# Hand-ordered pair attentions, halved first loads, weight splits moved, and the last expert's scatter in fp32

## What was changed

The first four slots are loaded and split in halves; x comes in a half, a half and a whole tile, the second tile behind four slots. The head parameters are loaded later. Fourteen matmuls of zeros precede the first turn. The pair attentions of `pe_ab` and `pe_c` are written out by hand, with parts of the second tile's output projection, or of the q and k projections, between pairs; ACT's and DVE's orders in C follow the same list, and the splits of the late slots move. In `dve_ffn` the rows of tile 1 are formed ahead of late splits. The last expert's result is scattered with single fp32 matmuls from `y`, without its high and low parts; its additions move into `dve_rows`. The memory attention's output parts are reordered too.

```diff
+    def round_half(self, name, half):
+
+        p = self.p
+        i, t = self.slot[name], self.turned[name]
+        cols = slice(half * SLOT // 2, (half + 1) * SLOT // 2)
+        p.act.wait_ge(*self.landed[i][half].at(name, ("lower", "upper")[half]))
+        p.nc.scalar.activation(p.part_hi[t][i][:, cols], p.raw[t][i][:, cols], ACT.Copy).then_inc(*self.rounded.step((name, half)))
...
+def pe_four_halves(p, slot, out, hi, lo, kh, start, stop):
+
+    pe = p.pe
+    for half in range(2):
+        pe.wait_ge(*p.ring.split.at(slot, half))
+        w_hi, w_lo = p.ring.parts(slot)
+        for k in range(2 * half, 2 * half + 2):
+            kk = kh * 4 + k
+            mm = product(p.nc, out, hi[:, kk, 0:P], lo[:, kk, 0:P],
+                         w_hi[:, k * 512:(k + 1) * 512], w_lo[:, k * 512:(k + 1) * 512],
+                         start=(start and k == 0), stop=(stop and k == 3))
+    return mm
...
+def pe_first_rows(p, n, bank, name, between=None):
+
+    for kh in range(2):
+        p.pe.wait_ge(*p.v.at("x", 0, kh))
+        mm = pe_four_halves(p, (0, n + kh), p.bank[bank][:, :], p.x_hi, p.x_lo, kh, kh == 0, kh == 1)
+        if kh == 0 and between is not None:
+            between()
+    mm.then_inc(*p.t.step((name, 0, n, 0)))
...
+def pe_out_heads(p, st, n, half, kks, hi, lo):
+
+    for kk in kks:
+        slot = (st, n + 2 * (kk // 4) + half)
+        w_hi, w_lo = p.ring.ready(slot)
+        cols = slice(kk % 4 * 512, (kk % 4 + 1) * 512)
+        mm = product(p.nc, p.bank[2 + half][:, :], hi[:, kk, P:2 * P], lo[:, kk, P:2 * P], w_hi[:, cols], w_lo[:, cols],
+                     start=(kk == 0), stop=(kk == KT - 1))
+    if kks[-1] == KT - 1:
+        mm.then_inc(*p.t.step(("used", slot), ("acc", st, 1, half)))
+
+
+def pe_out_rest(p, st, n, first, hi, lo):
+
+    pe_out_part(p, st, n + 1, 0, 1, 0, hi, lo, last=True)
+    for half in range(2):
+        pe_out_part(p, st, n + 2 + half, 0, half, 1, hi, lo, last=False)
+    p.pe.wait_ge(*p.small_landed[st + 1].at("mem"))
+    for b in range(4):
+        pe_turn_block(p, p.mem_row[:, b // 2, b % 2 * 512:(b % 2 + 1) * 512], 4 + b, "mem_turned", st + 1, b)
+    for half in range(2):
+        pe_out_heads(p, st, n, half, range(first, KT), hi, lo)
...
 def pe_start(p):
+    p.pe.wait_ge(*p.g.at("warm"))
+    for _ in range(14):
+        p.nc.tensor.matmul(p.bank[7][:, 0:P], p.cols[:, :], p.cols[:, :], start=True, stop=True, skip_group_check=True)
     p.pe.wait_ge(*p.identity_landed.at("identity"))
-    for n in range(4):
-        p.pe.wait_ge(*p.x_landed[n // 2].at("x"))
-        pe_turn_block(p, p.rows[:, n // 2, n % 2 * 512:(n % 2 + 1) * 512], n, "rows_turned", -1, n)
+    for half in range(2):
+        p.pe.wait_ge(*p.x_landed[half].at("x"))
+        pe_turn_block(p, p.rows[:, 0, half * 512:(half + 1) * 512], half, "rows_turned", -1, half)
...
+            pe.wait_ge(*p.x_landed[2].at("x"))
+            pe_turn_block(p, p.rows[:, 1, half * 512:(half + 1) * 512], 2 + half, "rows_turned", -1, 2 + half)
+
+    if st:
+        pe_rows_block(p, st, 0, 0, 4, p.x_hi, p.x_lo, "u", x=True)
+        pe_rows_block(p, st, 2, 0, 5, p.x_hi, p.x_lo, "vg", between=lambda: second_rows(0))
...
@@ pe_ab
+    scores(0)
+    pe_meanwhile(p, 7, 7)
+    scores(1)
+    pe_meanwhile(p, 7, 7)
+    scores(2)
+    turn(0)
+    two((4, 5))
+    scores(3)
+    weigh(0)
+    turn(1)
+    two((0, 1))
+    scores(4)
+    weigh(1)
+    turn(2)
+    two((2, 3))
+    scores(5)
+    weigh(2)
+    turn(3)
+    pe.wait_ge(*p.s.at("heads_turned", st, 1, 2))
+    second_out(0, 0, 2)
+    scores(6)
+    weigh(3)
+    turn(4)
+    pe.wait_ge(*p.s.at("heads_turned", st, 1, 3))
+    second_out(1, 0, 2)
+    scores(7)
+    weigh(4)
+    turn(5)
+    second_out(0, 2, 4)
+    weigh(5)
+    turn(6)
+    second_out(1, 2, 4)
+    weigh(6)
+    turn(7)
+    weigh(7)
+    pe.wait_ge(*p.v.at("cat_parts", st, PAIRS[6][-1]))
+    pe_out_part(p, st, 6, 0, 0, 0, g["cat_hi"], g["cat_lo"], last=True)
+    pe.wait_ge(*p.v.at("cat_parts", st, PAIRS[7][-1]))
+    pe_out_rest(p, st, 6, 4, g["cat_hi"], g["cat_lo"])
...
@@ pe_c
+    free("kT", 0, 0)
+    project(q0[0])
+    scores(0)
+    project(q0[1])
+    scores(1)
+    project(q0[2], q0[3])
+    turn(0)
+    scores(2)
+    free("kT", 0, 1)
+    project(k0[0])
+    weigh(0)
+    turn(1)
+    project(k0[1])
+    scores(3)
+    weigh(1)
+    turn(2)
+    project(k0[2], k0[3])
+    weigh(2)
+    turn(3)
+    free("qT", 1, 0)
+    project(q1[0])
+    scores(4)
+    project(q1[1])
+    weigh(3)
+    project(q1[2])
+    scores(5)
+    project(q1[3])
+    turn(4)
+    free("kT", 1, 0)
+    project(k1[0])
+    weigh(4)
+    turn(5)
+    project(k1[1], k1[2], k1[3])
+    weigh(5)
+    free("qT", 1, 1)
+    second_out(0, 0, 2)
+    scores(6)
+    second_out(0, 2, 4)
+    scores(7)
+    free("kT", 1, 1)
+    second_out(1, 0, 4)
+    turn(6)
+    second_out(0, 4, 6)
+    weigh(6)
+    turn(7)
+    second_out(1, 4, 6)
+    weigh(7)
+    pe.wait_ge(*p.v.at("cat_parts", st, PAIRS[6][-1]))
+    pe_out_part(p, st, 12, 0, 0, 0, g["cat_hi"], g["cat_lo"], last=True)
+    pe.wait_ge(*p.v.at("cat_parts", st, PAIRS[7][-1]))
+    pe_out_rest(p, st, 12, 6, g["cat_hi"], g["cat_lo"])
...
@@ pe_experts and the last scatter
+def pe_scatter_last(p, e):
+
+    pe, nc = p.pe, p.nc
+    pe.wait_ge(*p.s.at("pickT", e))
+    pe.wait_ge(*p.s.at("y_four", e, 1))
+    pe.wait_ge(*p.v.at("y_four", e))
+    pe.wait_ge(*p.s.at("y_pair", e))
+    for tt in range(TT):
+        for half in range(2):
+            if half:
+                pe.wait_ge(*p.v.at("y_pair", e))
+            nc.tensor.matmul(p.bank[SCATTER_BANK[tt, half]][:, :], p.pickT[0:SLOTS, tt, :].bitcast(F32),
+                             p.y[:, half * 512:(half + 1) * 512], start=True, stop=True, skip_group_check=True).then_inc(
+                *p.t.step(("scattered", e, half, tt)))
...
-    pe_meanwhile(p, 4, 9)
-    pe_scatter(p, count - 1, count)
+    pe_meanwhile(p, 4, 2)
+    pe_scatter_last(p, count - 1)
...
@@ dve_norm, dve_ffn, dve_experts
-        dve.wait_ge(*p.g.at("rstd", st, tt))
+    dve.wait_ge(*p.g.at("rstd", st, tt))
+    for half in range(2):
+        cols = slice(half * 512, (half + 1) * 512)
+        x = p.rows[:, tt, cols]
         dve.wait_ge(*p.v.at("centred", st, tt, half))
...
+            after = 0 if p.stages[st + 1][0].startswith("ffn") else 1
+            p.ring.subtract(*late[:after])
+            dve_rows(p, st, 1)
+            p.ring.subtract(*late[after:])
+        else:
+            p.ring.subtract(*late)
+    if final:
+        dve_rows(p, st, 1)
 
...
-    y_low(count - 1)
-    add(count - 1, (0,))
-    if following is not None:
-        dve_rows(p, st, 0)
-    add(count - 1, (1,))
+    if following is None:
+        for tt in range(TT):
+            for half in range(2):
+                dve_add(p, count - 1, tt, half)
 
...
@@ the first loads and splits
     names = p.ring.names
     eye = CONST["identity"][1]
-    x = lambda tt: nc.sync.dma_start(p.rows[:, tt, :], args["x"][0, tt * P:(tt + 1) * P, :]).then_inc(*p.x_landed[tt].step(("x",)))
-    x(0)
+    x = args["x"]
+    p.ring.in_halves(names[0:AHEAD])
     nc.sync.dma_start(p.consts[:, 0:eye], args["consts"][:, 0:eye]).then_inc(*p.identity_landed.step(("identity",)))
-    p.ring.fetch(names[0])
-    x(1)
+    for half in range(2):
+        cols = slice(half * 512, (half + 1) * 512)
+        nc.sync.dma_start(p.rows[:, 0, cols], x[0, 0:P, cols]).then_inc(*p.x_landed[half].step(("x",)))
+        if half == 0:
+            p.ring.fetch(names[0])
     p.ring.fetch(*names[1:4])
+    nc.sync.dma_start(p.rows[:, 1, :], x[0, P:2 * P, :]).then_inc(*p.x_landed[2].step(("x",)))
     nc.sync.dma_start(p.consts[:, eye:], args["consts"][:, eye:]).then_inc(*p.const_landed.step(("consts",)))
...
-    pe_meanwhile(p, 4, 16)
+    pe_meanwhile(p, 4, 8)
     pe_turn_rows(p, moe, 0, (0,))
     pe_meanwhile(p, 4, 3)
     pe_turn_rows(p, moe, 0, (1,))
-    pe_meanwhile(p, 4, 4)
     tensor_program(p, behind)
 
...
     dve_experts(p, moe, N_EXP, following=moe + 1)
+    dve_rows(p, moe, 0)
     dve_x(p, moe + 1, 0)
     dve_rows(p, moe, 1)
     vector_program(p, behind)
```

More of the change, by code:

```diff
@@ L154, in __init__ @@
         self.landed = self.landings("landed")
[L155 removed]
+        self.x_landed = [self.steps(f"x_landed{tt}", 16) for tt in range(3)]
         self.identity_landed = self.steps("identity_landed", 16)
@@ L567, in subtract, with in_halves, subtract_half @@
                                       ALU.subtract).then_inc(*self.split.step((name,)))
+    def in_halves(self, names):
+        for name in names:
+            (_, src), = self.load[name]
+            self.load[name] = [("lower", src[:, 0:2, :]), ("upper", src[:, 2:4, :])]
+    def round_half(self, name, half):
[4 more added lines that the diff above has]
+        p.nc.scalar.activation(p.part_hi[t][i][:, cols], p.raw[t][i][:, cols], ACT.Copy).then_inc(*self.rounded.step((name, half)))
+    def subtract_half(self, name, half):
```

(183 more changed lines are left out.)

73 lines of the change are left out of this document (26 added, 47 removed).

## The program it belongs to

```python
for i in range(DEPTH):                      # DEPTH = 2
    x = layer_norm_2(ALPHA * x + 0.5 * swiglu_2(x, ...), ...)
    y = mixer_ab(x, ...) if i % 2 == 0 else mixer_c(x, ...)   # 16 heads of 64 each
    x = layer_norm_2(ALPHA * x + y, ...)
    x = layer_norm_2(ALPHA * x + memory_attn(x, mem, ...), ...)
    x = layer_norm_2(ALPHA * x + 0.5 * swiglu_2(x, ...), ...)
```

## The kernel as it stood

| what | value |
|---|---|
| time, median of 3 | 2575.17 us (2572.96 to 2576.72) |
| the profiled execution: its own time; its span | 2571.12 us; 2569.9 us |
| PE (TensorE) busy | 2513.0 us, 98% |
| DVE busy; ACT (ScalarE) busy | 1050.9 us, 41%; 820.9 us, 32% |
| DMA moved | 641.51 MB, mean 250 GB/s |
| chain of work that ended last | PE 92%, DVE 5%, ACT 1%, issue 1% |
| PE waiting for normalised rows (DVE L1843) | 8.3 us in 11 waits |
| PE waiting for softmax results (DVE L2077, L2075) | 5.1 us in 4 waits, 2.9 us in 2 |
| PE waiting for ACT pT L1512 (turned probabilities) | 4.7 us in 4 waits |
| identity matmuls at the start of C's pairs (2182.45, 2184.72) | 1.28 and 1.83 us |

### Profiler output for the unedited kernel

The page is one execution under the profiler, slowest core; times in us unless marked ns, Lnnn a source line. Parts: engine busy times, 40 slices in busy tenths (PEclk is TensorE's granted clock), DMA queues, the critical chain, the costliest instruction groups (busy, mean ns, idle before and its releaser), DMA issues.

```text
span 2569.9 us, 40653 instructions
## 1 busy us (share of the span) xinstructions
PE 2513.0 (98%) x18155; PEld 1785.7 (69%) x18155; DVE 1050.9 (41%) x1488; ACT 820.9 (32%) x1138; POOL 143.1 (6%) x143
## 2 busy tenths in 40 slices
PE   8999999999999999999999999899999999899998
PEld 6899885444444444444448987797998988798897
DVE  5755562010101010010116558746556545655554
ACT  5444342110101101010113445544444443634442
POOL 2200120000000000000000001000000003400000
PEclk9999999999999999999999999999999999999999
DMA  7565468999999999999985544356655646264651
GB/s 259 201 211 188 163 213 332 370 362 386 376 358 374 390 377 356 377 388 355 377 300 192 189 166 148 122 173 203 202 169 196 197 149 245 84 211 164 218 187 55
DMA packets 335287, 641.51 MB, mean 250 GB/s; under 512 B 15621, under 2 KB 128433, under 8 KB 334977
## 3 DMA queue, kind: packets, MB, share of 16 engines
q1 hardware_dynamic: 330000, 618.64, 67.5%
q0 software_dynamic: 5104, 20.20, 2.4%
HBM read 637.72 MB, written 1.05 MB: 249 GB/s over the span
## 4 chain that ended last, share of the span: by engine, by line
PE 92%; DVE 5%; ACT 1%; issue 1%; DMA 0%; POOL 0%; SPq 0%; DVEq 0%
PE bank L593 17%; PE bank L591 17%; PE bank L592 17%; PE bank L1213 15%; PE bank L1227 8%; PE bank L1260 7%; PE bank L1282 4%; DVE part_lo L566 2%; PE bank L1245 1%; PE bank L987 1%; PE bank L958 1%; PE bank L603 1%; DVE x_rows L1843 1%; PE bank L1199 1%; ACT part_hi L558 1%; DVE stats L1823 1%
## 5 line engine op out<-in xcount | busy, mean ns | idle before, releaser
L566 DVE TENSOR_TENSOR part_lo<-raw,part_hi 128x2048 fp32r<-128x2048 f32 x153 | 348.0, 2289 | 172.2 <-ACT part_hi L558 172.1
L591 PE MATMUL bank<-x_hi,turned_part_hi 128*128 128x256 f32 x1440 | 401.0, 278 | 0.0
L592 PE MATMUL bank<-x_lo,turned_part_hi 128*128 128x256 f32 x1440 | 398.9, 277 | 0.0
L593 PE MATMUL bank<-x_hi,turned_part_lo 128*128 128x256 f32 x1440 | 398.8, 277 | 0.0
L558 ACT ACTIVATE part_hi<-raw 128x2048 fp32r<-128x2048 f32 x153 | 289.3, 1909 | 16.9 <-DMA raw<-in_mem_w_kv_dram 6.8
L591 PEld LDWEIGHTS bank<-x_hi,turned_part_hi 128*128 128x128 f32 x1440 | 270.7, 188 | 4.3 <-issue 1.0
L592 PEld LDWEIGHTS bank<-x_lo,turned_part_hi 128*128 128x128 f32 x1440 | 270.9, 188 | 3.2
L593 PEld LDWEIGHTS bank<-x_hi,turned_part_lo 128*128 128x128 f32 x1440 | 270.6, 188 | 0.0
L566 DVE TENSOR_TENSOR turned_part_lo<-turned_raw,turned_part_hi 128x2048 fp32r<-128x2048 f32 x98 | 223.1, 2307 | 89.9 <-ACT turned_part_hi L558 88.5
L1213 PE MATMUL bank<-raw,expert_in 128*64 128x512 f32 x896 | 214.1, 598 | 0.0
L591 PE MATMUL bank<-part_hi,x_hi 128*128 128x512 f32 x528 | 210.3, 398 | 1.5 <-DVE part_lo L566 1.1
(11 more groups left out here) (272 smaller groups left out, 3495.4 us busy)
## 6 DMA issues: line engine op xcount, KB each, us to landing
raw<-in_exp_w_gate_dram SPq DMA_DIRECT2D x112, 512.0 KB, 6.7
raw<-in_exp_w_up_dram SPq DMA_DIRECT2D x112, 512.0 KB, 7.8
raw_hi<-in_exp_w_gate_dram SPq DMA_DIRECT2D x112, 512.0 KB, 8.4
raw_hi<-in_exp_w_up_dram SPq DMA_DIRECT2D x112, 512.0 KB, 9.2
raw<-in_exp_w_down_dram SPq DMA_DIRECT2D x56, 1024.0 KB, 12.8
raw_hi<-in_exp_w_down_dram SPq DMA_DIRECT2D x56, 1024.0 KB, 14.2
raw<-in_ffn_w_down_dram SPq DMA_DIRECT2D x55, 1024.0 KB, 5.0
turned_raw<-in_ffn_w_gate_dram SPq DMA_DIRECT2D x70, 512.0 KB, 4.1
```

The costliest lines, as they stand in the source:

```text
L566: p.nc.vector.tensor_tensor(p.part_lo[t][i][:, :], p.raw[t][i][:, :], p.part_hi[t][i][:, :].bitcast(F32), ALU.subtract).then_inc(*self.spl ...
L591: nc.tensor.matmul(out, stat_hi, move_hi, start=start, stop=False, skip_group_check=True)
L592: nc.tensor.matmul(out, stat_hi, move_lo, start=False, stop=False, skip_group_check=True)
L593: return nc.tensor.matmul(out, stat_lo, move_hi, start=False, stop=stop, skip_group_check=True)
```

## Timing with the edit

Run time went down by 1.0%.

| | before | after |
|---|---|---|
| median | 2575.94 us (2572.96 to 2576.72, and a stray 2855.06; without the stray 2575.17 us) | 2546.81 us (2544.89 to 2548.86) |
| ratio of after to before | | 0.9895, 95% interval 0.9883 to 0.9908 |
| profiled execution: its own time; span | 2571.12; 2569.9 us | 2548.86; 2547.6 us |
| PE busy | 2513.0 us | 2512.1 us |
| PE idle (span less busy) | 56.9 us | 35.5 us |

The account below looks back on a forecast made before the run. The prediction took TensorE as the bound, busy for 98% of the span. Its terms, 4 + 4 + 5 + 3 + 2.5 = 18.5 us, were cut to 15, giving 2560 us, within 2550 to 2569.

Parts of the forecast that it names:

- The bound: Whole kernel: TensorE is busy for 98% of the span, idle about 57 us, so only idle time, filler and tails can be won.
- real products between the pairs should cover about half: AB and C attentions: products between head pairs cover half of 9.4 and 8.2 us idle, winning 4 and 5 us.
- The start: First rows and second weight slot: products some 5 us earlier, x tile 1's turn takes back about 1, net 4 us.
- The expert tail: Last down product to next stage's first product, 11.6 us: no high/low split of y, fp32 scatters, adds moved; 3 us won.
- The stage ends: Rows ahead of late splits, centrings ahead of rstd: 2 of 8.3 us waiting won, and 0.5 at the very end.
- the opposite outcome in the prediction: Out projections and next stages: late weight splits and rows eat the gain, adding a few us, to 2582; slower 0.03.
- The discount: Whole sum: 18.5 us taken as 15, as such gains are partly given back at the next wait.

## Review

### Why the prediction was right in direction and too small

Forecast were 2560 us, within 2550 to 2569, faster with 0.88. Measured were 2546.81 us. **The main cause of the 29.1 us (28.4 without a stray execution of before, 27.0 by the ratio) is the new order in the attention stages: with these stages alone put back the kernel took 2567.52 us, so they carry 20.7.** The time in which TensorE is busy stayed as it was (2513.0 and 2512.1 us); idle time between the head pairs and before the turn of normalised rows went, from 56.9 to 35.5 us in the whole span.

- **The bound was right.** TensorE was busy for 98% of the time, and the gain came out of idle time and filler, and, what the forecast did not have, out of stretches at the lower clock.
- **The step that failed first: "real products between the pairs should cover about half", 4 us in AB and 5 in C.** By the traces AB gave 7.9 us and C 6.4. Idle time in AB fell from 9.4 to 3.2 us, in C from 8.2 to 3.2: about two thirds, not half. The rest is time busy: 1.7 us in AB, where a stretch at the lower clock went, and 1.4 in C. With C alone put back the kernel lost 8.1 us. In AB the cover came from two sides: TensorE's order (put back alone: the stretch grows by 3.3 us) and two weight splits moved out from between the pairs (put back alone: 2.3 us). The forecast counted only the first and saw the second as a risk.
- **A term was missing: the memory attentions.** The diff reorders the end of that stage and the prediction had no number for it. The two stages gave 7.2 us, from 107.5 and 108.3 to 104.3 each. With the old order put back each took 106.0 us, so the order is worth 3.4 of the 7.2; it puts one more output part between the last sum of tile 0 and its turn. The rest lies outside the order of TensorE.
- **A second missing term: the clock.** Idle time was priced at its own length. Behind some waits of 0.9 to 2.7 us TensorE ran for a while at the lower level (512-column matmuls 0.43 us apart instead of 0.23), and a 10 us window with such a stretch shows a granted clock of 0.83, which makes 1.7 us lost (an estimate, 0.17 of 10 us). The same matmuls of C took 3.95 us in one trace and 5.54 in another, 1.6 more. The row of the AB pairs that the forecast used had the sign of it, a granted clock of 0.97. Executions differ in how many such stretches they have. Twelve timed executions of the kernel before have a mean clock of 0.995 to 0.997 and 2571.67 to 2578.07 us, and on the whole the slower they are the lower it is; of the changed kernel three of four have 0.999. The traced execution of before had 0.998, the one of after 0.997, which fits that the traces show 22.3 us and the medians 29.1. The trace that the forecast was worked out from was one of the mildest of its kind.
- **The start: 4 us forecast, 3.5 measured in the two traces.** The net was right, and two sizes in it were off and cancelled. The second weight slot's products ran 6.2 us earlier (13.41 instead of 19.58), not 5. A part of this had no term: with the fourteen matmuls of zeros ahead of the turns the first products started 0.23 us apart, where before they started 0.43 apart up to 16.91 (the matmuls of zeros were not run alone). And the turn of x tile 1 took back 2.0 us and not 1, since its first product waited 0.97 us for split x. The traced execution lost some of the gain to a stretch at the lower clock at 40 us (0.84 there). The seven kernels with the new start reach the same turn 1.0 to 5.4 us earlier than before, the middle one 4.2; the least of them has a clock of 0.67 at 40 us.
- **The expert tail: 3 us forecast, 2.1 measured** (11.6 to 9.5 us). An fp32 scatter of 0.9 us each was right (3.67 us for four); filler and the waits for the rows (1.00 us) and for split x (0.40 us) remained behind them.
- **The stage ends: 2 us forecast as a gain; the order that was to bring it costs.** The waits for normalised rows fell by more than that, from 8.3 us to 1.7. But rows ahead of late splits made TensorE wait 5.9 us for weight splits, at all four boundaries behind an ffn stage: 1.08 us three times and 2.66 once, there with a stretch at the lower clock behind it. With that order put back these waits are gone, the waits for rows are 4.3 us instead of 1.7, one of 1.9 us for `h` is there, and the kernel is 2.9 us faster, 2543.90 us. This was the very mechanism of the opposite outcome in the prediction, and it was real, but smaller than the gains.
- **The discount was wrong in size.** 18.5 us were cut to 15 because such gains are "partly given back at the next wait". Two places gave something back: the ffn ends 2.9 us, and the first expert's matmuls, which took 16.9 us before and 19.1 after. The latter has an idle interval whose cause is open, 1.09 us before and 2.00 after. Against this stand 7.2 us without a term, and AB's two parts, which gave more together (8.0 us) than each alone (3.3 and 2.3).

Not settled: which part of the new norm (sums interleaved with their statistics, or both centrings first) brought the other 3.8 us of the memory attentions, about 1.3 of them a stretch at the lower clock. It was not run alone.

### What to carry to other kernels

When one engine is nearly full, list every idle interval in the stretches that the diff touches, one by one, and ask of each what now stands in front of it; a stage that the diff reorders in ten lines (here 7.2 us) counts as much as one rewritten in fifty. A wait has two sides: work put into it on the waiting engine and work taken off the engine that it waits for; look for both. When you move a split behind something urgent, look at who needs that split next: here the rows came earlier, but the splits came late at four boundaries, 5.9 us of waiting, and the kernel was 2.9 us faster without that move.

### What the runs showed of the hardware

Idle time of TensorE can cost more than its length. Behind a wait of 2.35 us in AB and behind waits of 1.56 and 0.80 us in a memory attention the granted clock fell to the lower of its two levels for part of a 10 us window (0.83 in the window). It isn't certain for a given wait. The same wait of 2.37 us in C had such a stretch behind it in one trace (0.84) and none in another (1.00). A wait of 2.66 us for a weight split, which stands in six of the traces, had one behind it in five and none in the sixth. Nor is a stretch paid in full each time: the second memory attention of before has one and the first has none, and TensorE is busy for 1.3 us more in the second, but the stage is only 0.8 us longer (108.3 against 107.5), since a wait of 0.48 us behind the first is missing behind the second. So two traces of kernels with a few such waits differ by several microseconds that no instruction order explains, and the mean granted clock of each execution, 0.995 to 0.999 here, goes with it on the whole.
